# Last 32-row join transposed by TensorE, diagonal copies and a norm's low part on GpSimd, the norm's spread inside a filler unit

**Trace summary.** The page is one execution under the profiler, slowest core; times in us unless marked ns, Lnnn a source line. Parts: engine busy times, 40 slices in busy tenths (PEclk is TensorE's granted clock), DMA queues, the critical chain, the costliest instruction groups (busy, mean ns, idle before and its releaser), DMA issues.

```text
span 1515.6 us, 22723 instructions
## 1 busy us (share of the span) xinstructions
PE 1433.0 (95%) x9692; PEld 817.4 (54%) x9692; DVE 514.3 (34%) x991; ACT 302.0 (20%) x482; POOL 176.2 (12%) x47
## 2 busy tenths in 40 slices
PE   9999999999998999999999999999999999999996
PEld 8999899988886873333333333333333333333332
DVE  3782417582806542321321312222222213122222
ACT  5765463431212320100100100010010001000001
POOL 4776530000002700000000000000000000000000
PEclk9999999999999999999999999999999999999999
DMA  7654420301028529999999999999999999999992
GB/s 242 192 166 140 139 84 3 111 3 56 3 86 327 190 114 381 427 427 427 428 427 428 428 428 427 427 428 428 429 427 428 427 428 428 428 427 428 427 428 116
DMA packets 78028, 461.82 MB, mean 305 GB/s; under 512 B 5425, under 2 KB 47921, under 8 KB 53266
## 3 DMA queue, kind: packets, MB, share of 16 engines
q1 hardware_dynamic: 77970, 460.95, 74.7%
HBM read 459.88 MB, written 1.05 MB: 304 GB/s over the span
## 4 chain that ended last, share of the span: by engine, by line
PE 45%; DMA 43%; DVE 9%; issue 1%; ACT 1%; POOL 0%; POOLq 0%; SPq 0%; DVEq 0%
DMA scr<-in_w_gate_up 43%; PE ps L952 12%; PE ps L643 6%; PE ps L459 4%; PE ps L460 4%; PE ps L461 4%; PE ps L982 3%; DVE scr L1505 2%; DVE scr L1507 2%; PE ps L959 1%; DVE scr L1586 1%; PE ps L486 1%; PE ps L927 1%; DVE scr L1502 1%; DVE arena L1776 0%
## 5 line engine op out<-in xcount | busy, mean ns | idle before, releaser
L952 PE MATMUL ps<-ring,arena 128*64 128x512 f32 x1536 | 344.1, 595 | 10.5 <-DMA ring<-in_w_gate_up 10.4
L952 PEld LDWEIGHTS ps<-ring,arena 128*64 128x64 f32 x1536 | 106.6, 137 | 231.1 <-issue 195.2
L982 PE MATMUL ps<-scr,arena 128*64 128x512 f32 x1024 | 226.8, 595 | 0.0
L1319 ACT ACTIVATE arena<-arena 128x512 f32<-128x512 f32 x32 | 20.2, 630 | 869.9 <-DVE arena L1770 869.9
L1770 DVE TENSOR_SCALAR arena<-ps 128x512 f32<-128x512 f32 x32 | 22.1, 692 | 442.5 <-PE ps L959 442.5
L982 PEld LDWEIGHTS ps<-scr,arena 128*64 128x64 f32 x1024 | 70.7, 137 | 152.2 <-issue 127.9
L952 PE MATMUL ps<-scr,arena 128*64 128x512 f32 x512 | 116.6, 597 | 31.3 <-DMA scr<-in_w_gate_up 31.3
L459 PE MATMUL ps<-scr_r 128*128 128x256 f32 x448 | 129.8, 290 | 0.9 <-DVE scr_r L1358 0.9
L1822 POOL TENSOR_TENSOR ring_r<-ring,scr_r 128x2048 fp32r<-128x2048 f32 x26 | 120.1, 4624 | 62.9 <-ACT scr_r L1039 62.8
L460 PE MATMUL ps<-scr_r 128*128 128x256 f32 x448 | 126.7, 283 | 0.0
L461 PE MATMUL ps<-scr_r,ring_r 128*128 128x256 f32 x448 | 126.6, 283 | 0.0
(11 more groups left out here) (370 smaller groups left out, 1601.5 us busy)
## 6 DMA issues: line engine op xcount, KB each, us to landing
ring<-in_w_gate_up SPq DMA_DIRECT2D x96, 2048.0 KB, 24.1
scr<-in_w_down SPq DMA_DIRECT2D x64, 2048.0 KB, 20.9
scr<-in_w_gate_up SPq DMA_DIRECT2D x32, 2048.0 KB, 25.9
ring<-in_w_in SPq DMA_DIRECT2D x37, 1024.0 KB, 5.3
ring<-in_proj_a SPq DMA_DIRECT2D x4, 1024.0 KB, 5.3
ring<-in_proj_b SPq DMA_DIRECT2D x2, 2048.0 KB, 8.5
ring<-in_w_out SPq DMA_DIRECT2D x2, 2048.0 KB, 11.5
cst<-in_consts SPq DMA_DIRECT2D x1, 1168.0 KB, 13.1
```

The costliest lines, as they stand in the source:

```text
L952: ins = mm(ps[s, 4 + n % 2, :], xgT[:, par_, k, 64 * q:64 * q + 64], gu_slot(k // 2)[:, 2048 * (k % 2) + 512 * n:2048 * (k % 2) + 512 * (n ...
L982: ins = mm(ps[64 * n:64 * n + 64, 6, :], actT[:, j, 64 * h:64 * h + 64], dn_slot(h)[:, j, 512 * n:512 * (n + 1)], start=h == 0 and j == 0, ...
```

**Old kernel.**

| what | value |
|---|---|
| median of 3 runs | 1521.39 us (1517.21 to 1521.47) |
| the profiled execution: its time, its span | 1517.37 us, 1515.6 us |
| busy: PE (TensorE), DVE (VectorE), ACT (ScalarE), POOL (GpSimd) | 1433.0, 514.3, 302.0, 176.2 us |
| chain of waits, share of the span | PE 45%, DMA 43%, DVE 9%, issue 1%, ACT 1% |
| three inverses, from first seed product to the next stage | 226.66 to 253.41, 309.07 to 335.86, 384.81 to 412.05 us |
| norm's row sums start, `branch(4)` starts | 471.04, 489.54 us |
| first expert product | 565.67 us |
| DMA rate, slices of 37.9 us from 492.6 us on | 190, 114, 381, then 427 to 429 GB/s, 116 in the last |

**Reference program.**

```python
def _gated_delta_chunked(q, k, v, g, beta):
    ...
    m = jnp.where(strict, jnp.einsum('bhnik,bhnjk->bhnij', k_beta, k) * decay, 0.0)
    eye = jnp.eye(CHUNK, dtype=f32)
    t_inv = lax.linalg.triangular_solve(eye + m, jnp.broadcast_to(eye, m.shape),
                                        left_side=True, lower=True, unit_diagonal=True)
    u = jnp.matmul(t_inv, v * beta[..., None])
    w = jnp.matmul(t_inv, k_beta * jnp.exp(gc)[..., None])
    ...

def _rwkv7_branch(p, mu, w0, w2, a0, a2, g2, k_k, k_a, r_k, ln_w, ln_b):
    ...
    var = jnp.mean(jnp.square(o - mean), axis=-1, keepdims=True)
    o = ((o - mean) * lax.rsqrt(var + RWKV_GN_EPS)).reshape(Bsz, S, RWKV_WIDTH) * ln_w + ln_b
    bonus = jnp.sum(r_h * k_h * r_k, axis=-1, keepdims=True) * v_h
    return (o + bonus.reshape(Bsz, S, RWKV_WIDTH)) * gg

def reference(x, norm_mix, w_in, gdn_conv, gdn_A_log, gdn_dt_bias, gdn_norm,
              ...
    ...
        merged = (jax.nn.sigmoid(gate_a.astype(jnp.float32)) * (y_a @ proj_a[l])
                  + jax.nn.sigmoid(gate_b.astype(jnp.float32)) * (y_b @ proj_b[l]))
        x = x + (merged @ w_out[l]).astype(x.dtype)
        h = _rmsnorm(x, norm_ffn[l])
        x = x + _moe(h, router_w[l], router_b[l], w_gate_up[l], b_gate_up[l], w_down[l], b_down[l])
```

**Patch.** In the last level before the corner (`l == LEVELS - 2`) TensorE also computes the transposed product into the second half of the bank, with the operands exchanged. VectorE then takes both halves with one predicated copy, in place of two copies and two 32x32 transposes per group. The diagonal copies into `TT` go from VectorE to GpSimd, with a semaphore `tt_diag` that TensorE waits for at the end of `inverse`. In the norm, the low part `RV_low` is computed on GpSimd after its sixth late panel, ScalarE takes high panel 5 before the square root rather than after it, and the eight spread products stand after the first piece of filler unit 11 rather than after its fourth.

```diff
--- before.py
+++ after.py
@@ -592,6 +592,9 @@
                     for q in range(4):
                         for r in (lo, hi):
                             ins = mm(cell(r, 4 + g, 0, q), G[r, g, 1, q, :], WS[r, g, q, :], start=True, stop=True)
+                        if l == LEVELS - 2:
+                            for r in (lo, hi):
+                                ins = mm(cell(r, 4 + g, 1, q), WS[r, g, q, :], G[r, g, 1, q, :], start=True, stop=True)
                     ins.then_inc(S("t_ready"), 1)
 
                 def corner_first(g):
@@ -630,6 +633,7 @@
                 corner_second(3)
                 pe.wait_ge(S("t_done"), 28 * (v + 1))
                 pe.wait_ge(S("tt_ready"), 4 * (v + 1))
+                pe.wait_ge(S("tt_diag"), 4 * (v + 1))
 
             pe.wait_ge(S("head_done"), 8)
             inverse(0)
@@ -859,13 +863,14 @@
             for n in range(2, 4):
                 piece(10, n, 1)
             pe.wait_ge(S("pj_taken"), 2)
-            for n in range(4):
-                piece(11, n, 0)
+            piece(11, 0, 0)
             pe.wait_ge(S("norm_inverse"), 3)
             for m in range(8):
                 ins = mm(ps[:, 4 + m // 2, T * (m % 2):T * (m % 2 + 1)], spread(m, True), RV2, start=True, stop=True)
                 if m % 2:
                     ins.then_inc(S("norm_spread"), 1)
+            for n in range(1, 4):
+                piece(11, n, 0)
 
             for u in range(4, 8):
                 branch(u, ybh, ybl)
@@ -1280,9 +1285,9 @@
                 act.wait_ge(S("rmu_read"), q + 1)
                 af(R[0][:, 512 * q:512 * (q + 1)], R[10][:, 512 * q:512 * (q + 1)], ACT.Square).then_inc(S("rvs_ready"), 1)
             take_high2(4)
+            take_high2(5)
             act.wait_ge(S("norm_sums"), 1)
             af(RV, ps[64:80, 4, 0:T], ACT.Sqrt, scale=1.0 / 64, bias=cst[64:80, K_COL + 2:K_COL + 3]).then_inc(S("norm_roots"), 1)
-            take_high2(5)
             for q in range(4):
                 act.wait_ge(S("yb_ready"), q + 1)
                 af(ybh[:, 2 * q:2 * q + 2, :], W3[10][:, 2 * q:2 * q + 2, :], ACT.Copy).then_inc(S("input_high"), 1)
@@ -1484,11 +1489,6 @@
             def inverse(v):
                 four = lambda r, b, w: ps[r, b, T * w:T * (w + 1)].rearrange("p (u t) -> p u t", u=4)
 
-                def diagonal(g):
-
-                    dve.wait_ge(S("t_done"), 28 * v + 4 * (LEVELS - 2) + g + 1)
-                    V.tensor_copy(TT[lo, 4 * g:4 * g + 4, 0:64], G[lo, g, 1, :, :])
-
                 for l in range(LEVELS - 1):
                     keep = msk[:, P * l:P * (l + 1)].rearrange("p (w t) -> p w t", w=2).unsqueeze(2).broadcast_to([P, 2, 4, 64])
                     for g in range(4):
@@ -1496,21 +1496,11 @@
                             dve.wait_ge(S("ti_ready"), 4 * v + g + 1)
                         dve.wait_ge(S("t_ready"), 28 * v + 4 * l + g + 1)
                         if l == LEVELS - 2:
-                            for r in (32, 96):
-                                join = ps[r:r + 32, 4 + g, 0:T].rearrange("p (u t) -> p u t", u=4)[:, :, 0:32]
-                                V.tensor_copy(G[r:r + 32, g, 0, :, 0:32], join)
-                                ins = V.transpose(G[r - 32:r, g, 1, :, 32:64], join)
-                            ins.then_inc(S("t_done"), 1)
+                            V.copy_predicated(G[:, g, :, :, :], keep, ps[:, 4 + g, :].rearrange("p (w u t) -> p w u t", w=2, u=4)).then_inc(S("t_done"), 1)
                         else:
                             V.copy_predicated(G[:, g, 0, :, :], keep[:, 0], ps[:, 4 + g, 0:T].rearrange("p (u t) -> p u t", u=4)).then_inc(S("t_kept"), 1)
                             dve.wait_ge(S("t_kept"), 20 * v + 4 * l + g + 1)
                             V.transpose(G[:, g, 1, :, :].rearrange("p u t -> p (u t)"), G[:, g, 0, :, :].rearrange("p u t -> p (u t)")).then_inc(S("t_done"), 1)
-                        if l == LEVELS - 2:
-                            if g == 1 and v < 2:
-                                dve.wait_ge(S("tt_zeroed"), v + 1)
-                            if g:
-                                diagonal(g - 1)
-                diagonal(3)
                 for g in range(4):
                     dve.wait_ge(S("t_ready"), 28 * v + 4 * (LEVELS - 1) + g + 1)
                     V.tensor_copy(TT[lo, 4 * g:4 * g + 4, 64:P], four(lo, 4 + g, 0)).then_inc(S("t_done"), 1)
@@ -1628,8 +1618,7 @@
             V.memset(RV2.bitcast(F32), 0.0)
             dve.wait_ge(S("norm_roots"), 3)
             then(V.reciprocal(RV, RV))
-            then(V.tensor_copy(RV_high, RV))
-            V.tensor_tensor(RV_low, RV, RV_high.bitcast(F32), ALU.subtract).then_inc(S("norm_inverse"), 1)
+            V.tensor_copy(RV_high, RV).then_inc(S("rv_high"), 1)
             gated(2, 1)
 
             def branch_low(q):
@@ -1830,15 +1819,25 @@
             pool.wait_ge(S("u_ready"), 28)
             by_head = lambda r: r.rearrange("p (h t) -> p h t", h=HEADS)
             Q.tensor_tensor(by_head(X), by_head(R[3][:, 0:1024]), tb[:, 1, 0, :].unsqueeze(2).broadcast_to([P, HEADS, P]), ALU.mult).then_inc(S("gx_ready"), 1)
+            def diagonal(v):
+
+                for g in range(4):
+                    pool.wait_ge(S("t_done"), 28 * v + 4 * (LEVELS - 2) + g + 1)
+                    if v < 2:
+                        pool.wait_ge(S("tt_zeroed"), v + 1)
+                    Q.tensor_copy(TT[lo, 4 * g:4 * g + 4, 0:64], G[lo, g, 1, :, :]).then_inc(S("tt_diag"), 1)
+
             pool.wait_ge(S("cc_ready"), 1)
             Q.memset(TT[:, :, 0:64], 0.0).then_inc(S("tt_zeroed"), 1)
-
-            pool.wait_ge(S("tt_zeroed"), 1)
+            diagonal(0)
+
             pool.wait_ge(S("gsolve_ready"), 5)
             Q.memset(TT[:, :, 0:64], 0.0).then_inc(S("tt_zeroed"), 1)
+            diagonal(1)
 
             pool.wait_ge(S("rbn_read"), 4)
             Q.tensor_tensor(W3[8], W3[8], cols8(P_LNB), ALU.add).then_inc(S("r8_ready"), 1)
+            diagonal(2)
 
             for hp in range(4, 12):
                 q, half = hp // 2, hp % 2
@@ -1846,6 +1845,12 @@
                 w, low = (r[late_slot[q]][:, :, T * half:T * (half + 1)] for r in (panel, panel_r))
                 top = high2[hp % 3] if hp < 8 else highw[q - 4][:, :, T * half:T * (half + 1)]
                 Q.tensor_tensor(low, w, top.bitcast(F32), ALU.subtract).then_inc(S("low_ready"), 1)
+                if hp == 5:
+
+                    pool.wait_ge(S("low_ready"), 32)
+                    pool.wait_ge(S("rv_high"), 1)
+                    Q.tensor_tensor(RV_low, RV, RV_high.bitcast(F32), ALU.subtract).then_inc(S("norm_inverse"), 1)
+                    pool.wait_ge(S("norm_inverse"), 3)
 
 
 _NAMES = ["x", "w_in", "rwkv_w0", "rwkv_w2", "rwkv_a2", "rwkv_g2", "proj_a", "proj_b", "w_out", "norm_ffn", "router_w", "router_b",
```

**Outcome.** The edit saved 0.91% of the run time.

The kernel with the change took 1507.81 us (median of 5 runs, 1505.29 to 1509.79), against 1521.39 us before (5 runs, 1517.21 to 1522.36): ratio 0.9909, 95% interval 0.9898 to 0.992. That is 13.6 us faster. The two profiled executions have spans of 1515.6 and 1503.5 us, 12.1 us apart.

The account below looks back on a forecast made before the run. The expert phase was taken as bound by its DMA weight stream at 427 to 429 GB/s, freed only by the mixer phase before it; 1521.4 - 2.4 (inverses) - 6 (norm) gives about 1513 us, 8 in 10 between 1508 and 1518.5.

Parts of the forecast that it names:

- the one for the inverses: In the last join of the three inverses, one predicated copy replaces VectorE's copies and transposes: 0.8 us saved each, 2.4 us together.
- The norm's term: In the norm, an earlier spread starts the branch about 3.2 us earlier, with shorter waits and 2 us from the clock: about 6 us.
- The step to the end: From mixer phase to kernel end: what the mixer gains before the expert phase should reach the end one for one.

**Why the prediction was wrong.**

**The direction was right, the size too small.** The forecast was 8.4 us less, 1513 us, with 8 in 10 between 1508 and 1518.5; measured were 13.6 us less, 1507.81 us, 0.2 us below that range.

**The main cause of the measured outcome is TensorE's granted clock.** The mean clock of a whole execution was 0.983 to 0.988 in 29 runs of the kernel before (mean 0.986) and 0.992 to 0.996 in the five runs of the changed one (mean 0.994), without overlap. The part of the span that the clock withheld, (1 - clock) x span, is (1 - 0.986) x 1519.5 = 21 us before and (1 - 0.994) x 1506 = 9 us after: up to 12 of the 13.6 us, as far as TensorE sets the pace in those stretches. In the two traces the stages behind the three inverses alone became 1.6, 3.0 and 4.1 us shorter, with the clock at their start at 0.67, 0.56 and 0.59 before and at 1.00 after, and none of TensorE's instructions in them was changed.

**The term that failed is the one for the inverses.** The prediction gave them 0.8 us each, 2.4 us, from the shorter join, and took TensorE as nearly saturated there. In the trace before TensorE is idle for 2.0 us in each inverse, 1.3 us of them in the join while it waits for VectorE, and the stages behind ran on at the lower clock; the forecast put that at nothing. The joins themselves gave 0.4, 0.4 and 0.9 us, 1.8 us together, less than forecast; with the stages behind them the term is 1.8 + 8.7 = 10.4 us in the two traces. By the medians it is smaller: the joins' part of the change alone gained 4.0 us, and added to the norm's part it gained 7.3 us (1515.06 to 1507.81). The same mechanism had been counted at the norm, where the profile before showed the clock at 0.65, but the granted clock behind the inverses, 0.56 to 0.67, was not read.

**What each part of the join's change does.** With only the new products added, TensorE was idle 1.4 us per inverse, the clock behind the inverses stayed at 0.59 to 0.84 and the kernel took 1523.9 us, which is not clear of the time before (ratio 0.9997 to 1.0032). With only the diagonal copies moved to GpSimd, it was idle 1.5 us, the clock stayed at 0.53 to 0.67 and the kernel took 1521.7 us, the time of before. With both, but VectorE's old copies and transposes, idle time was 0.9 us and the clock 1.00 behind two of the three, yet the kernel took 1519.7 us against 1520.8 (ratio 0.9983 to 1.0006). So neither half raises the clock behind the first inverse by itself, and both together do. Products added twice, with VectorE's work unchanged, also brought 1.00 behind the first inverse, which shows that TensorE's own occupation counts, and cost 4.9 us of longer inverses; that kernel took 1522.4 us, 1.6 us more than before.

**The norm's term was about right, for the kernel as a whole.** Forecast were 6 us, 3.2 of them from the earlier branch, the rest from its short waits and the clock. With the norm's part alone the kernel took 1515.1 us, 6.3 us less. In the trace of the whole change the branch starts 3.3 us earlier after the row sums, the branch runs at 1.00 and not 0.88, and by the router's transposes 5.9 us are gained. Not foreseen: a second wait for the output projection's low parts, two of 2.0 and 2.3 us in place of one of 2.6, because their weights come in late (ScalarE waited 4.1 us for the DMA), so that the branch's stage is only 0.5 us shorter; and 2.8 us lost in the router's stage, which ran at 0.69 in this execution. The low part on GpSimd (0.72 us) and the diagonal copies (0.40 us) were off the chain, and the predicated copy took 0.73 us against an estimate of 0.7.

**The step to the end held.** The first expert product came 11.9 us earlier, and the span was 12.1 us shorter.

**What stays open.** The joins alone gained 4.0 us (ratio 0.9976, 0.9961 to 0.9991) and the norm alone 6.3 us, 10.3 together, 3.3 less than both at once. In the trace of the joins alone the stages from the first inverse to the row sums gained 8.7 us, and the start, branch, router's stage and experts lost 3.9, 1.3, 2.8 and 1.6 us against the trace of before, which itself was 4 us faster than the median of its kernel. The ten runs of the joins alone spread from 1509.62 us at a mean clock of 0.994 to 1518.72 us at 0.987, so the share at the lower clock differs from run to run. One profile per kernel cannot say how often each of these comes. Nor is it settled why equal idle time in the inverse left the clock up at some inverses and not at others, whether the number of products counts beside the idle time, or why the router's stage ran at 0.69 in six of the eight traces and at 1.00 in those of before and of the norm alone. Whether the predicated copy adds anything beside its shortness was not separated: with it 5 of 6 stretches kept the clock, without it, at nearly the same idle time, 3 of 6.

**What to carry to other kernels.**

Before pricing a change by the wait that it removes, read the granted clock of the stages behind that wait, at every place where the pattern repeats: in the two traces here the stages behind were worth 8.7 us and the shorter inverses 1.8. Short idle gaps of TensorE in a dependent chain can cost more than their own length, and removing only part of the idle time may give nothing at all, as with the diagonal copies moved alone (idle time 2.0 to 1.5 us, no gain). Give such a gain a wide range: the runs of the kernel before lay 8 us apart, from 1516.72 us at a mean clock of 0.988 to 1525.07 us at 0.983.

**What the runs showed of the hardware that was not expected.**

The clock did not follow a single long wait. In the kernel before a gap of 2.6 us ahead of the output projection's second half was followed by 3 us at 0.50; after the change two gaps of 2.0 and 2.3 us near the same place were followed by 1.00, while the router's stage, behind gaps of 0.3 and 0.4 us, fell to 0.69. The Trainium skill, page "TensorE: Matmul & The Clock Gate", Part 1, says that the gate's observation is free-running, not tied to the kernel's start, and that the number of products that one kernel runs at the lower clock at its start varies from run to run. The runs agree that the share varies: the kernel with the products added twice had mean clocks from 0.985 to 0.990 and times from 1520.6 to 1528.4 us.
